# Side work ahead of both value products in an attention loop of an encoder trunk

## What was changed

In a pair with one slot, the side work moves from between the two value products to the place between the logit products and both of them. The last pair of a run has three value products, and there it moves ahead of all three. The first pair of a run, which has one value product, and the pairs with two slots keep their order.

```diff
                 if c < 255:
                     logit(G + 2)
                     logit(G + 3)
+                side_slot(c, 0)
                 two = any(row[1] == 0 for row in SIDE_AT.get(c, ()))
-                side_slot(c, 0)
-                if c % 16 == 0:
+                if not two:
                     side_slot(c, 1)
-                    times_value(G)
-                elif c % 16 == 15:
+                if c % 16 != 0:
                     times_value(G - 1)
-                    times_value(G)
-                    if not two:
-                        side_slot(c, 1)
+                times_value(G)
+                if c % 16 == 15:
                     times_value(G + 1)
-                else:
-                    times_value(G - 1)
-                    if not two:
-                        side_slot(c, 1)
-                    times_value(G)
                 if two:
                     side_slot(c, 1)
```

## The program it belongs to

```python
def one_block(args):
    ...
    logits = jnp.einsum('bqhjd,bkhjd->bhjqk', qi, k).astype(jnp.float32)
    p = jax.nn.softmax(logits + bias[None, :, None], axis=-1)    # (B, H, 2, Qb, S)
    a = p[:, :, 0] - lam * p[:, :, 1]                            # (B, H, Qb, S)
    return jnp.einsum('bhqk,bkhe->bqhe', a.astype(v.dtype), v)   # (B, Qb, H, 2d)
```

## Baseline

| what | before |
|---|---|
| time, median of 3 runs | 1899.55 us |
| time of the profiled execution | 1898.72 us |
| span of the profiled execution, slowest core | 1897.7 us |
| TensorE busy, share of the span | 1772.4 us, 93% |
| ScalarE busy | 1046.2 us, 55% |
| VectorE busy | 1066.0 us, 56% |
| from 300 to 560 us (attention): TensorE, ScalarE, VectorE busy | 242.7, 213.5, 158.0 of 260 us |
| from 560 to 700 us (attention): the same | 127.2, 114.5, 94.3 of 140 us |

### One profiled run, no edit

One profiled execution on the slowest core, in us unless ns is written; L12 is line 12 of the kernel. 1 busy time (PEld: TensorE's weight loads), 2 busy tenths in 40 slices (PEclk: granted clock), 3 DMA queues, 4 the chain that ended last, 5 costly groups with the idle time before them and its releaser, 6 DMA issues.

```text
span 1897.7 us, 36166 instructions; the slowest of 8 cores (1882.4 to 1897.7 us)
## 1 busy us (share of the span) xinstructions
PE 1772.4 (93%) x12527; PEld 970.3 (51%) x12527; DVE 1066.0 (56%) x2300; ACT 1046.2 (55%) x1479; POOL 198.8 (10%) x260
## 2 busy tenths in 40 slices
PE   5798799999988999899999999999999999999995
PEld 3575455566655665554444444444544444444442
DVE  3773456656656668776553555422628554255575
ACT  3564678888877888864440345135765453044411
POOL 0001223223222222000001000110000000000000
PEclk8999899999999999999999999999999999999998
DMA  9425798776889986134366343815004445024342
GB/s 222 139 68 91 155 207 149 150 145 121 178 191 204 223 160 150 48 101 154 119 192 125 100 156 117 150 39 84 12 20 136 150 148 187 1 92 150 119 151 89
DMA packets 124321, 246.41 MB, mean 130 GB/s; under 512 B 13168, under 2 KB 87152, under 8 KB 123376
## 3 DMA queue, kind: packets, MB, share of 16 engines
q0 software_dynamic: 83104, 86.52, 26.9%
q1 hardware_dynamic: 40896, 157.31, 25.8%
q10 hardware_dynamic: 144, 0.26, 0.0%
HBM read 241.44 MB, written 60.29 MB: 159 GB/s over the span
## 4 chain that ended last, share of the span: by engine, by line
PE 75%; DVE 7%; issue 7%; DMA 6%; ACT 5%; DVEq 0%; POOL 0%; SPq 0%; ACTq 0%; POOLq 0%
PE psum L785 27%; PE psum L831 12%; PE psum L660 9%; PE psum L643 5%; PE psum L869 3%; PE psum L842 3%; PE psum L850 3%; DMA wcs<-arena 2%; PE psum L713 2%; PE psum L705 2%; ACT arena L1042 1%; PE psum L514 1%; DMA arena<-w_in 1%; PE psum L709 1%; ACT arena L1033 1%
## 5 line engine op out<-in xcount | busy, mean ns | idle before, releaser
L785 PE MATMUL psum<-arena 128*128 128x512 bf16 x2464 | 534.8, 379 | 3.1 <-DVE arena L1379 1.4
L785 PEld LDWEIGHTS psum<-arena 128*128 128x128 bf16 x2464 | 240.0, 98 | 295.2 <-issue 9.4
L660 PE MATMUL psum<-arena 128*128 128x129 bf16 x4096 | 317.1, 222 | 17.0 <-DVE arena L1348 15.0
L660 PEld LDWEIGHTS psum<-arena 128*128 128x128 bf16 x4096 | 253.2, 98 | 116.5 <-issue 86.2
L831 PE MATMUL psum<-arena 128*128 128x512 bf16 x1408 | 308.0, 379 | 0.0
L1535 DVE TENSOR_TENSOR arena<-psum,arena 128x512 f32<-128x512 f32 x264 | 180.5, 687 | 209.3 <-ACT arena L1068 163.9
L1038 ACT ACTIVATE arena<-psum 128x1024 bf16<-128x1024 f32 x244 | 243.5, 1023 | 86.8 <-PE psum L644 80.7
L1068 ACT COPY arena<-psum 128x512 f32<-128x512 f32 x264 | 152.3, 581 | 168.4 <-PE psum L785 168.1
L831 PEld LDWEIGHTS psum<-arena 128*128 128x128 bf16 x1408 | 136.9, 98 | 161.2
L643 PE MATMUL psum<-arena 64*128 64x512 bf16 x512 | 177.4, 382 | 27.6 <-ACT arena L1033 11.1
L1042 ACT ACTIVATE arena<-psum,arena 128x1024 bf16<-128x1024 f32 x168 | 181.2, 1113 | 34.1 <-PE psum L644 30.3
(11 more groups left out here) (168 smaller groups left out, 1867.6 us busy)
## 6 DMA issues: line engine op xcount, KB each, us to landing
arena<-wcs SPq DMA_DIRECT2D x88, 896.0 KB, 8.0
arena<-x SPq DMA_DIRECT2D x48, 512.0 KB, 6.2
arena<-w POOLq DMA_DIRECT2D x44, 512.0 KB, 9.0
wcs<-arena POOLq DMA_DIRECT2D x88, 256.0 KB, 7.5
wcs<-arena POOLq DMA_DIRECT2D x44, 384.0 KB, 5.1
w2s<-w POOLq DMA_DIRECT2D x44, 256.0 KB, 7.5
arena<-dft SPq DMA_DIRECT2D x8, 1024.0 KB, 10.4
out<-arena SPq DMA_DIRECT2D x15, 512.0 KB, 2.6
```

Of the source, the lines that this page charges most:

```text
L660: i = mm(psum[:, c0:c0 + 129], lhsT=Pb[G % 4][:, idx * 128:(idx + 1) * 128], rhs=Vp[h // 2][:, kt, h % 2, 0:129], start=(pos == 0 and idx ...
L785: i = mm(bank(b), lhsT=left[:, kk, :], rhs=right[:, kk, :], start=(first and kk == 0), stop=(kk == 3), skip_group_check=True)
```

## Measured

Change in run time: +1.9%.

The kernel with the change takes 1934.42 to 1937.35 us, where the kernel before takes 1897.6 to 1904.93 us. The ratio is 1.0186, with a 95% interval of 1.0162 to 1.0209: about 35 us slower.

A forecast was written before the change was run, and what follows sets the result against it. In attention TensorE and ScalarE were taken as both nearly full, handing buffers to each other. 48 x 0.45 + 96 x 0.2, about 41 us, less some 3 and 5 us, gave about +33 us: 1932 us, between 1908 and 1960.

The forecast's parts named there:

- The mechanism: In attention, side work of 0.65 us delays the value product of G-1, so the exponential of G+3 starts about 0.53 us late.
- The loop: One attention pair: exponential 1.02, to logits 0.13, to next group 0.32, side work 0.65, values 0.63: 2.75 us, against 2.22.
- The sum: Over 16 runs in attention: about 41 us from paying pairs, less some 3 and 5 us, about +33 us.
- the pairs without a table that alternate with table pairs: Attention pairs alternating with table steps, 6 of 16: about half the delay absorbed, 0.2 us each for 96.
- Pairs in a row without tables: Attention pairs in a row without table steps, 3 of 16: an estimated 0.45 us each for 48.
- pairs with two slots of side work: Attention pairs with two slots: some 3 us taken off the cost of about 41 us.
- The relief: Value products waited 14.4 us for the table multiplication; side work ahead hides at most about 0.5 us each, 5 us taken back.
- The other side: In attention, slack in ScalarE absorbs the late buffers and only the hidden table waits count: about 1893 us.

## Looking back

### Why the prediction was right

**The cause.** The change makes the kernel slower, 1.0186 times the time before, because the value product of step G-1 on TensorE returns its probability buffer later, by the length of the side work (a few matmuls of other stages, 0.66 us in the pairs read from the trace), and ScalarE's exponential of step G+3 needs that buffer, one of four. ScalarE's waits for value products rose from 6.7 to 61.1 us on core 1. This closes a loop through both engines, from the exponential to logits, side work, value product and the next exponential. It was shown from three sides: with a fifth buffer, so that the exponential waits for a product one step older, the changed kernel takes 1.0009 times the time before instead of 1.0186; with the move made only in the 129 pairs (rounds c of the loop) whose exponential of step G+3 writes the buffer itself, it takes 1.0188 times, the full cost; and with the move made only in the 89 pairs whose step G+3 has a bias table, so that its exponential writes a scratch tile and VectorE multiplies the table in, 0.9996 times, nothing. The place of the side work shows no cost by itself.

**The mechanism, foreseen.** The prediction saw only 0.12 us between the end of the value product and the exponential that needs its buffer, and side work of 0.65 us to be put into that gap. From this it concluded that ScalarE would wait for the buffer and the logits for ScalarE; the logits' waits for exponentials went from 18.9 to 69.7 us on core 1. TensorE does not get round the side work: in the trace after, the value products start 0.66 us after it (657.83 to 658.49), and only their weight loads start earlier, at 658.33. The Trainium skill, page "TensorE: Matmul & The Clock Gate", section "Step-by-step: what each phase is for", states that matmuls stay in program order and only weight loads are pulled ahead; the trace agrees.

**The loop, a little short.** Its round was put at 2.75 us and is 2.96 us in the trace (657.50 to 660.46, from one odd logit product to the next; 2.22 us before). Two terms were too small: the exponential, taken as 1.02 us, is 1.11 us where a constant bias is applied, and from the first value product to the exponential that it releases it is 0.71 us instead of 0.63. The Trainium skill, page "ScalarE: Activation LUTs", section "What ACT_TABLE_LOAD costs", states that each operand given as one value per partition adds about 93 ns to an activation; the trace before agrees, with a mean of 1113 ns with the constant bias against 1023 ns without.

**The sum, right by offsetting errors.** The forecast was +33 us (1932 us), the measured +35 us, and that they agree so well is luck. The forecast put the pairs without a table that alternate with table pairs at 0.2 us each for 96 of them, 19 us, taking half of the delay to be absorbed. On core 1, 95 such pairs paid 52.9 us and the table pairs between them gave 22.0 us back: 30.9 us, or 0.33 us each. Pairs in a row without tables were put at 0.45 us each for 48 of them, about 22 us. Only 34 such pairs are moved; they paid 13.3 us, or 0.39 us each, and the first pairs of the runs (32 steps each), which keep their order, gave back 6.1 us, 7.2 us in all. The forecast then took off 3 us for pairs with two slots of side work; the pairs with two slots or none gave back 2.7 us. So one term was some 12 us too small, another some 15 us too large, and the 5 us of the next paragraph did not come.

**The relief, a wrong term.** The prediction took 5 us back because the side work would hide TensorE's waits for VectorE's bias multiplications. Moving the side work in the table pairs alone hid them (11.9 us of waits became 0.3) and brought nothing (ratio 0.9996), because the side work itself waits for VectorE, which empties the side work's one PSUM bank: all waits of TensorE for VectorE fell only from 17.0 to 13.7 us. They fell further only where the loop was slow: to 6.6 us in the full change and to 8.3 us with the table pairs left as they were. With the fifth buffer and the full change they were back at 17.3 us.

**The other side.** The forecast named 1893 us if ScalarE's slack absorbed the late buffers and only the hidden waits counted. The kernel with room for them, the one with five buffers, did not get there: 1.0009 times the time before. No run showed a gain from this order.

### What to carry to other kernels

A buffer that goes round between two engines is part of a loop. Here 0.66 us of side work, put in front of the product that returns the buffer, stood with its full length in a round of 2.96 us, where a pair had taken 2.22 us, though neither engine got more work. Before moving filler work on an engine that runs in order, look which of the instructions behind it gives something back, and how long before its use: here it was 0.12 us from the end of the value product to the exponential that needs its buffer. The Trainium skill, page "Perfetto Trace Analysis", section "Optimization Strategy", reads a gap that repeats on a busy engine as a possible lack of buffers; the runs agree, as one more buffer of 2 KiB per partition took ScalarE's waits for value products from 61.1 us to none and the time from 1.0186 to 1.0009 times that before.

### What the runs showed of the hardware

Part of a late release comes back in the next pair: after a pair that took 3.03 us instead of 2.47, the table pair, whose exponential does not wait for the buffer, took 2.35 instead of 2.59 (means on core 1). That the work which had become ready meanwhile ran closer together is the likely reason; no run tests it alone. And a wait for a late engine was not hidden by putting other work ahead of it, since that work depends on the same engine: with the side work moved in the table pairs alone, TensorE's waits for VectorE shrank only from 17.0 to 13.7 us, and the time stayed (ratio 0.9996).
